# A two-block transformer kernel: squares of the memory tokens on two engines, constants in two transfers, bias tables written later, transposes ahead of values

## What was changed

Four edits. (1) The constants go out in two transfers: the first 256 columns (identity and ones) ahead of the memory tokens as before, the other 1104 columns behind weight block 1, with a semaphore of their own that TensorE waits for once, before the first use of `perm96`. (2) The squares of the memory tokens get four buffers of 256 columns (the two of `SQ` cut in halves). ScalarE squares each even tile right behind its copy, VectorE each odd tile; from tile 4 on each square first waits for the sum of the tile four before. TensorE's wait for x moves behind the first block's products. (3) The six writes to `bounce` move from before weight block 2 to behind the four key copies. (4) In the neighbourhood loop the transposes of step s-2 stand ahead of the values of step s-3.

```diff
@@ -194,6 +194,7 @@
     s_bias = [sem("bias_landed0"), sem("bias_landed1")]
     s_mask = sem("mask_landed")
     s_first = sem("consts_mem_landed")
+    s_rest = sem("consts_rest_landed")
     s_vecs, s_x = sem("vectors_landed"), sem("x_landed")
     s_bounce = sem("bounce_written")
     s_mla = sem("mla_tables_landed")
@@ -628,6 +629,7 @@
     latent = [x for j in range(4) for x in (("k", j), ("q", 2 * j), ("q", 2 * j + 1))]
     latent_banks = (2, 5, 0, 1, 3, 4)
     squares = (SQ[0], SQ[1], TMP[0], TMP[1])
+    mem_squares = [SQ[k % 2][:, 256 * (k // 2):256 * (k // 2) + 256] for k in range(4)]
 
 
     def mod_turn(pe, l, bk):
@@ -880,10 +882,15 @@
                 ins = pe.transpose(P[bk][:, 128 * i:128 * i + 128], K0.MIN[i][:, 128 * k:128 * k + 128], cst("ident"))
             ins.then_inc("memT", k)
             free[bk] = [("memT_out", k)]
-        square_sum(("mem", 0), 6, C, range(8), SQ)
-        pe.wait_ge("x_in", 3)
+        opening(6)
+        for k in range(8):
+            pe.wait_ge("square", ("mem", 0), k)
+            pe.matmul(P[6][:, 0:C], cst("ones"), mem_squares[k % 4], k == 0, k == 7).then_inc("sumsq", ("mem", 0), k)
+        free[6] = [("rs", ("mem", 0))]
         for b in range(4):
             feature(U.kvk[b], K0.MH, normed("mem"))
+            if b == 0:
+                pe.wait_ge("x_in", 3)
             for k in two(b):
                 bk = 6 + k % 2
                 opening(bk)
@@ -913,6 +920,7 @@
         head_sum("ql", 6, cst("ones"), S, 128, (1, 0))
         opening(7)
         pe.wait_ge("krg")
+        pe.wait_ge("consts_in")
         pe.matmul(P[7][64:96, :], cst("perm96")[64:96, 64:96], E0.KR[64:96, :], True, True).then_inc("krot")
         free[7] = [("krt",)]
         feature(U.pool[1], HR1, normed("mix0"))
@@ -1109,10 +1117,10 @@
         for s in range(35):
             if s < 32:
                 neighbour_scores(s)
+            if 2 <= s < 34:
+                neighbour_transposes(s - 2)
             if s >= 3:
                 neighbour_values(s - 3)
-            if 2 <= s < 34:
-                neighbour_transposes(s - 2)
         project_out(U.mix_out[1], O1.M, lambda kk, ss: [("ol", "na", kk)])
         memory_attention(1)
 
@@ -1614,8 +1622,12 @@
         for k in range(0, 8, 2):
             act.wait_ge("memT", k)
             act.activation(K0.MT[:, k, :], P[k % 4][:, 0:C], ACT.Copy).then_inc("memT_out", k)
+            if k >= 4:
+                act.wait_ge("sumsq", ("mem", 0), k - 4)
+            act.wait_ge("memT_out", k)
+            act.activation(mem_squares[k % 4], K0.MT[:, k, :], ACT.Square).then_inc("square", ("mem", 0), k)
+        sq_free[0], sq_free[1] = ("sumsq", ("mem", 0), 6), ("sumsq", ("mem", 0), 7)
         act.wait_ge("eps")
-        squares_of(("mem", 0), SQ, K0.MT, C, range(8), lambda k: ("memT_out", k))
         convert(0)
         act.wait_ge("vec_in")
         norm("mem", [(P[6], C, 0, None)], K0.MH, [])
@@ -2313,6 +2325,10 @@
         for k in range(1, 8, 2):
             dve.wait_ge("memT", k)
             dve.tensor_copy(K0.MT[:, k, :], P[k % 4][:, 0:C]).then_inc("memT_out", k)
+            if k >= 4:
+                dve.wait_ge("sumsq", ("mem", 0), k - 4)
+            dve.wait_ge("memT_out", k)
+            dve.tensor_tensor(mem_squares[k % 4], K0.MT[:, k, :], K0.MT[:, k, :], ALU.mult).then_inc("square", ("mem", 0), k)
         convert(0)
         dve.wait_ge("vec_in")
         dve.wait_ge("memT_out", 6)
@@ -3043,20 +3059,14 @@
 
             stream(u.i + 1)
 
-        sp.dma_start(CST[:, :], A["cst"]).then_inc(s_first)
+        sp.dma_start(CST[:, 0:256], A["cst"][:, 0:256]).then_inc(s_first)
         sp.dma_start(K0.MIN[0][:, :], A["mem"][0, 0:128, :]).then_inc(s_first)
         sp.dma_start(K0.MIN[1][:, :], A["mem"][0, 128:256, :]).then_inc(s_first, "mem_in")
         sp.dma_start(VEC[:, :], A["vec"]).then_inc(s_vecs, "vec_in")
         stream(1)
+        sp.dma_start(CST[:, 256:CN], A["cst"][:, 256:CN]).then_inc(s_rest, "consts_in")
         for i in range(4):
             sp.dma_start(K0.XIN[i][:, :], A["x"][0, 128 * i:128 * i + 128, :]).then_inc(s_x, "x_in", i)
-        sp.wait_ge("zeros")
-        b = A["bounce"]
-        sp.dma_start(b[0:128].rearrange("(a n) -> a n", a=1), ZB[0:1, :]).then_inc(s_bounce)
-        sp.dma_start(b[128 + RPB:256 + RPB].rearrange("(a n) -> a n", a=1), ZB[0:1, :]).then_inc(s_bounce)
-        for h in range(0, 16, 4):
-            sp.dma_start(b[128 + 29760 * h:128 + 29760 * (h + 4)].rearrange("(h c n) -> h c n", h=4, c=64),
-                         bass.AP(A["na_rpb"].tensor, 465 * h, [[465, 4], [0, 64], [1, 465]])).then_inc(s_bounce, "bounce", h)
         before(U.mla_kv)
         sp.wait_ge(*whole(U.kvv[3]))
         sp.dma_start(E0.INV[:, :, :], A["poolinv"]).then_inc(s_mla)
@@ -3076,6 +3086,13 @@
                 ins.then_inc(s_kr)
             else:
                 ins.then_inc(s_kr, "kr_in")
+        sp.wait_ge("zeros")
+        b = A["bounce"]
+        sp.dma_start(b[0:128].rearrange("(a n) -> a n", a=1), ZB[0:1, :]).then_inc(s_bounce)
+        sp.dma_start(b[128 + RPB:256 + RPB].rearrange("(a n) -> a n", a=1), ZB[0:1, :]).then_inc(s_bounce)
+        for h in range(0, 16, 4):
+            sp.dma_start(b[128 + 29760 * h:128 + 29760 * (h + 4)].rearrange("(h c n) -> h c n", h=4, c=64),
+                         bass.AP(A["na_rpb"].tensor, 465 * h, [[465, 4], [0, 64], [1, 465]])).then_inc(s_bounce, "bounce", h)
         sp.wait_ge("qf", 7)
         before(U.ff[0][1][7][1])
         sp.wait_ge(*whole(U.ff[0][1][7][1]))
```

## The computation

```python
mkv = (rms_norm(mem, mem_tok_norm_g) @ w_mem_kv).reshape(B, 256, 2, MEM_HEADS, MEM_HEAD_DIM)
mem_k = rms_norm(mkv[:, :, 0], mem_k_g)
mem_v = mkv[:, :, 1]
for i in range(DEPTH):
    h = rms_norm(x, mix_norm_g[i])
    if i % 2 == 0:      # pooling and latent attention (8 heads)
        ...
    else:               # neighbourhood attention, 16 heads of 64, with a table of biases rpb
        ...
        s = s + bias
        p = softmax(s)
        c = p @ v_window
    x = x + memory_cross_attention(...)
    x = x + squared_relu_mlp(...)
```

## Where the time went without the edit

| | |
|---|---|
| median of 3 runs | 3441.83 us (3441.31 to 3444.06) |
| profiled execution | 3441.64 us, span 3439.8 us |
| TensorE busy | 3323.8 us, 97% of the span |
| VectorE, ScalarE, GpSimd busy | 56%, 37%, 7% |
| mean granted TensorE clock | 0.985 |
| DMA traffic | 317 MB, 92 GB/s on average |

### Profiler output for the unedited kernel

How to read it: one execution, slowest core, us unless ns; L and a number is a source line. 1 busy time by engine, 2 the same in 40 slices (tenths; PEclk the granted TensorE clock), 3 DMA queues, 4 the chain that set the end, 5 groups by cost and what they waited for, 6 DMA issues and landing times.

```text
span 3439.8 us, 42053 instructions
## 1 busy us (share of the span) xinstructions
PE 3323.8 (97%) x17426; PEld 2647.6 (77%) x17426; DVE 1926.4 (56%) x3403; ACT 1259.7 (37%) x2209; POOL 230.3 (7%) x319
## 2 busy tenths in 40 slices
PE   7989999999999999999999899999999999899999
PEld 6747677887867678877897568888888887568887
DVE  5564578886764578886125675333335336664344
ACT  4453433334463433334112434332233213343333
POOL 1200000001050000000000001000001000000000
PEclk9999999999999999999999999999999999999999
DMA  5302145542212145553311021121111411113321
GB/s 179 103 24 86 38 159 168 174 165 87 85 49 80 43 159 180 175 164 102 118 59 45 19 76 62 58 66 62 62 62 65 134 62 44 56 61 98 98 92 68
DMA packets 210011, 317.00 MB, mean 92 GB/s; under 512 B 5304, under 2 KB 154426, under 8 KB 208540
## 3 DMA queue, kind: packets, MB, share of 16 engines
q1 hardware_dynamic: 194012, 243.00, 22.0%
q0 software_dynamic: 15808, 71.31, 6.1%
HBM read 300.66 MB, written 14.49 MB: 92 GB/s over the span
## 4 chain that ended last, share of the span: by engine, by line
PE 88%; DVE 7%; ACT 4%; DMA 1%; issue 1%; SPq 0%; ACTq 0%; DVEq 0%
PE ps L94 87%; ACT t L100 4%; DVE t L115 3%; DVE t L107 2%; PE ps L97 1%; DVE t L111 0%; DMA t<-in_w_mem_kv 0%; DVE t L121 0%; DVE ps L115 0%; DVE t L124 0%; DMA t<-in_w_in 0%; DVE ps L107 0%; DMA t<-in_mem 0%; DVE t L131 0%; DVE t L118 0%
## 5 line engine op out<-in xcount | busy, mean ns | idle before, releaser
L94 PE MATMUL ps<-t,t 128*128 128x512 f32 (+6 forms) x17008 | 3275.9, 362 | 88.8 <-DVE t L115 41.2
L94 PEld LDWEIGHTS ps<-t,t 128*128 128x128 f32 (+3 forms) x17008 | 2599.3, 186 | 740.6 <-issue 145.7
L100 ACT ACTIVATE t<-t 128x1024 fp32r<-128x1024 f32 (+5 forms) x1164 | 821.6, 738 | 1096.5 <-PE ps L94 852.8
L107 DVE TENSOR_TENSOR t<-t,t 128x1024 fp32r<-128x1024 f32 (+4 forms) x751 | 703.3, 968 | 584.7 <-ACT t L100 580.9
L100 ACT ACTIVATE t<-ps 128x512 f32<-128x512 f32 (+6 forms) x498 | 239.5, 508 | 738.5 <-PE ps L94 704.5
L115 DVE SCALAR_TENSOR_TENSOR t<-t,t,t 128x256 f32<-128x256 f32 (+2 forms) x919 | 433.7, 532 | 17.2 <-ACT t L100 10.8
L107 DVE TENSOR_TENSOR t<-ps,t 128x512 f32<-128x512 f32 (+5 forms) x309 | 190.7, 635 | 210.9 <-PE ps L94 170.7
L115 DVE SCALAR_TENSOR_TENSOR t<-ps,t,t 128x512 f32<-128x512 f32 (+2 forms) x252 | 155.0, 661 | 243.4 <-PE ps L94 223.3
L107 POOL TENSOR_TENSOR t<-t,t 128x64 f32<-128x64 f32 (+2 forms) x213 | 148.0, 719 | 1689.1 <-ACT t L100 1685.5
L100 ACT ACTIVATE t<-t,t 128x256 f32<-128x256 f32 (+4 forms) x272 | 143.4, 551 | 177.6 <-DVE t L107 127.3
L118 DVE COPY t<-ps 128x512 f32<-128x512 f32 (+4 forms) x108 | 49.4, 492 | 212.3 <-PE ps L94 202.4
(11 more groups left out here) (36 smaller groups left out, 256.6 us busy)
## 6 DMA issues: line engine op xcount, KB each, us to landing
t<-in_w_ff SPq DMA_DIRECT2D x64, 1024.0 KB, 5.4
t<-in_w_mlp SPq DMA_DIRECT2D x64, 1024.0 KB, 5.4
t<-in_ada_w POOLq DMA_DIRECT2D x48, 1024.0 KB, 5.9
t<-in_w_in SPq DMA_DIRECT2D x30, 1024.0 KB, 5.3
t<-in_w_qkv_o SPq DMA_DIRECT2D x12, 1024.0 KB, 5.1
t<-in_w_mem_kv SPq DMA_DIRECT2D x8, 1024.0 KB, 7.3
t<-in_w_mem_q SPq DMA_DIRECT2D x8, 1024.0 KB, 5.0
t<-in_w_mem_o SPq DMA_DIRECT2D x8, 1024.0 KB, 5.0
```

Of the source, the lines that this page charges most:

```text
L94: return Issued(self, self.e and self.e.matmul(o, l, r, start=start, stop=stop, skip_group_check=True))
L100: return Issued(self, self.e and self.e.activation(o, i, f, **kw))
L107: return Issued(self, self.e and self.e.tensor_tensor(o, a, b, op))
```

## Expected

TensorE, holding 88% of the chain, was taken as the bound, so only its waits counted; 1.65 + 2.2 + 7.3 + 2.9 + 4.2 = 18.25 us gave 3423.5 us, range 3420.0 to 3426.5 (3429.5 for 8 in 10).

## On the chip

Change in run time: -0.6%.

The changed kernel takes 3422.12 us (median of 4 runs, 3416.15 to 3426.12), the kernel before 3442.20 (4 runs, 3441.31 to 3444.06). The ratio is 0.994, 95% interval 0.9924 to 0.9956. The profiled execution took 3426.12, its span 3424.3: 15.5 less than before. It is the slowest of all nine executions of the change on record. Five more executions of the same kernel, taken later, have a median of 3419.60 (3416.24 to 3423.27); of all nine the median is 3420.1.

A forecast was written before the change was run, and what follows sets the result against it.

The forecast's parts named there:

- Constants, 1.65: Opening: with fewer constants ahead, the memory tokens land and their transposes start 1.65 us earlier; bounds 0.8 and 1.8.
- Squares, 2.2: Memory norm in the opening: squares on two engines bring the Newton step from 19.43 to 17.2, 2.2 us; bounds 1.2 and 2.6.
- Tables, 7.3: Before the third weight block: with the table writes later, TensorE's wait shrinks from 7.52 to 0.25, 7.3 us.
- the clock behind them, 2.9: Third weight block's stage: without the idle stretch the clock stays up, 7.73 us instead of 10.62, 2.9 us; bounds 0 and 3.5.
- terms 1 and 2: Opening: the gains from constants (1.65 us) and squares (2.2 us), together starting the first weight block 3.85 us earlier.
- term 3: Before the third weight block: the gain of 7.3 us from moving the table writes.
- rival (c): Opening: block 2 is late for another reason, so the table and clock gains fall away; gain 8.1 us, 3433.6, chance 0.05.
- Loop, 4.2: Neighbourhood loop: transposes ahead of values cover TensorE's waits, 4.2 us; lower end 0, upper end 5.8.
- 2.7 of the steady waits: Neighbourhood loop between head and tail: TensorE's 13 waits for ScalarE, 2.7 us in sum, would go.
- (a): Opening: a low clock follows the pause before the first weight block, the clock's gain is lost; gain 15.4 us, 3426.3, chance 0.12.
- (b): Neighbourhood loop: the reorder gives nothing or costs, transposes waiting where GpSimd's tables run; 3427.8 to 3428.6 us, chance 0.15.
- (d): SP's queue: table writes behind the key copies make the projection's second block late; slower, from 3442 us up, chance 0.03.

The follow-up runs named there:

- constants at once: The changed kernel with the constants in one transfer as before; 3424.29 us.
- squares on one engine: The changed kernel with all eight squares on ScalarE behind the copies, TensorE's wait for x keeping its new place; 3425.12 us.
- only the tables: The kernel before with only the six table writes moved behind the key copies; 3432.85 us.
- the experiment with eight buffers: The changed kernel with four more square buffers, so that no square waits for a sum; 3421.17 us.
- The filler: The changed kernel with the table writes in their old place and 44 unneeded matmuls between the second and third weight block; 3433.02 us.

## Review

### Why the prediction was right

**Constants, 1.65.** The transposes start at 6.50 instead of 8.16: 1.66, inside the bounds of 0.8 and 1.8. Other executions with the same transfers started them between 6.16 and 7.18, a gain of 1.0 to 2.0, so that the exact hit is partly luck. What it is worth further down isn't shown: 1.40 or 2.83 at the fifth stage (constants at once against the two executions of the change), and 0.52 without edit 2 (squares on one engine against only the tables, 10.60 and 10.08), with a spread of 1.1 to 1.4 between executions of one opening. Nobody waited for the rest of the constants.

**Squares, 2.2.** By the Newton step's distance from the transposes, 11.27 before, it was 1.42 in the profiled execution and 2.61 in the later one. The bounds, 1.2 to 2.6, hold the one and just miss the other. The step that was off is the beat of the sums: I took 0.57 each from the chain of before; it was 0.83 or 0.44 (two records each). I had named VectorE's end as "a tie of conversions and sums"; the experiment with eight buffers shows that the waits for the sums were in it.

**Tables, 7.3, and the clock behind them, 2.9.** With edit 3 alone the fifth stage comes 10.08 earlier, against 10.2 predicted. In the change the wait goes from 7.52 to 0.25 as said, and the third stage gives 2.71. The filler shows that the clock belongs to TensorE's idling. Its size is less sure than the 2.9 of one trace: behind the same stall the stage took 10.62, 9.76 and 10.02 us, which is 2.0 to 2.9 more than the 7.73 at full clock. The clock stays at 1.00 from 30 us to the fifth stage, as the list of signs had it. The cost at the new place is zero: the key copies ahead of the table writes are issued at 130.96 and the next weight block behind them at 158.77, both 11.7 earlier than before, and the queue is free from 147.31 to 158.77.

The prediction didn't say one thing plainly enough: terms 1 and 2 exist only through term 3. In rival (c) I left them their 3.85 and priced it at a gain of 8.1 without the tables' move; without it they were worth 0.6 at the fifth stage, and the gain of that kernel was the loop's alone. "From the Newton step to 46.32 the chain keeps its lengths" holds in the change (3.08 us earlier at the Newton step, 3.09 at the first two blocks), but not in rival (c), where a transfer, at a time of its own, ends the chain at 42.75.

**Loop, 4.2.** It was 7.45, in all kernels with the edit within 0.02, and this is the term that was mis-sized, beyond its upper end of 5.8. The mechanism was right: the step went from 2.03 to 1.85 on average, the last waits from 0.77 + 0.69 + 0.69 to 0.17 + 0.20. Where the gain lies can be read from TensorE's rows, cut at the first scores, the scores of steps 5 and 29, and the last values. Before:

```profile
966.76 1.13 PE L94 MATMUL ps<-t,t 64*128 64x256 f32 x8 [1.02 <-ACT t L100]
...
975.19 0.70 PE L94 MATMUL ps<-t,t 64*128 64x256 f32 x4
...
1023.94 0.70 PE L94 MATMUL ps<-t,t 64*128 64x256 f32 x4
...
1034.70 25.61 PE L94 MATMUL ps<-t,t 128*64 128x64 f32 x122 [0.69 <-ACT t L100]
```

After, where the second and third row begin with values (0.59 us) and only then come the scores, and the last one with the values of step 30, so that these points lie at 961.28, 1005.66 and 1014.05:

```profile
953.55 1.13 PE L94 MATMUL ps<-t,t 64*128 64x256 f32 x8 [1.02 <-ACT t L100]
...
960.69 1.29 PE L94 MATMUL ps<-t,t 128*64 128x128 f32 x12
...
1005.07 1.29 PE L94 MATMUL ps<-t,t 128*64 128x128 f32 x12
...
1013.46 31.73 PE L94 MATMUL ps<-t,t 128*64 128x128 f32 x153
```

The head went from 8.43 to 7.73 us, the 24 steps between from 48.75 to 44.38, the tail from 10.76 to 8.39: 0.70 + 4.37 + 2.37 = 7.44. Predicted were 0.4, then 2.7 less 0.3, and 1.4. The step that failed is "2.7 of the steady waits": the brackets show a wait only where a run of like instructions begins, and about half of the waiting lay inside a run. I had the other number at hand, 2.01 a step against the 1.88 of work that I added up, and of that 1.88 some was wait as well: the undisturbed step is 1.81 (1.82 on average over four). At 2.03 against 1.82 there were 5.1 us to win in 24 steps; the change wins 4.37 of them and leaves 0.7 in the slow steps (the one at 969.18).

**The rivals.** (a) The low clock did stay in the first block's stretch, 0.73 at 20 to 25 us, but nothing of it reached the third stage. (b) Fell: 7.45 us is neither zero nor less. What it names is there, at 0.15 us in one step of four: GpSimd's tables beside VectorE, where an output addition comes on top. The sign that I would be wrong, VectorE as TensorE's releaser in most steps, did appear in the weight loads: from 962 to 1008 us those of the transposes waited for VectorE 19 times in some 25 steps. The matmuls show no such wait there, and the loop gained all the same, so the sign was badly chosen. (c) and (d) fell with the rows of SyncE above.

**The sum.** 18.25 predicted. In the profiled execution the four terms of the opening were 1.66, 1.42, 7.27 and 2.71, which is the 13.06 of the fifth stage, and with the loop's 7.45 that gives the 20.51 at the retention layers' first weights. The loop gave 3.25 more than predicted, the squares 0.78 less, the clock 0.19 less. From there to the output this execution lost 5.0 us again, where the later one lost 0.2 of its 25.7; by medians the gain is 20.1. That the median came within 1.4 us owes something to this spread, since the fastest and the slowest execution of the change lie 10 us apart.

### What to carry to other kernels

Ahead of a wait for a transfer, first ask what sets the transfer's time. If it isn't the work that you speed up, that work is worth nothing until the transfer moves, and then worth all of it. Find a loop's waits by its period: take the distance between like rows over several steps, and compare it with the pure work of a step, best from a variant that can't wait; the brackets and the rows of waits show only what lies at the start of a run. And count an idle stretch of TensorE with the time that it costs afterwards, here 2.0 to 2.9 us behind 7.3 to 12.1.

### What the runs showed of the hardware

The column of the granted clock says 1.00 for 10 to 12 us in both executions of the change (stretches; length, TensorE's and weight loads' busy time and count, then VectorE, ScalarE, GpSimd, clock, DMA share, GB/s):

```profile
10.00:12.00 2.00, 2.00 (x6) 1.64 (x6) 0.08 (x1) 0.69 (x2) 0.00 (x0) 1.00 1.12 359
```

```profile
10.00:12.00 2.00, 2.00 (x11) 1.77 (x11) 0.90 (x3) 1.26 (x4) 0.00 (x0) 1.00 1.10 351
```

Both are busy throughout, and one does 6 records where the other does 11. The ratio of a record's time, 0.41 to 0.22 us, is close to that of the clock's two levels, so I read the first as 1.2 GHz; the column doesn't show it there, and this reading is inferred, not shown.

A filler matmul of 128 columns took 9.99 / 88 = 0.11 us a record, and 44 of them (88 records) kept the clock at 1.00 over a stretch that had been idle. A pair of VectorE's divisions (128x256 each) took 0.62 us alone and 0.67 to 0.87 beside GpSimd's table operations. The table writes from DRAM to DRAM took 10.20 us of SyncE's issue time in their new place and 15.36 in the old, where x and two weight blocks were on their way as well.
